# Scatter steps woven between the gather's column groups of a mixture-of-experts stage, with the transposes of the hidden rows behind the second group

### Which function is being tuned?

```python
def expert_block(args):
    xb, e = args
    return (jax.nn.silu(xb @ w_gate[e]) * (xb @ w_up[e])) @ w_down[e]

xs = x_pad[slot_tok].reshape(n_blocks, MOE_BLOCK, d)
ys = lax.map(expert_block, (xs, block_eid)).reshape(n_slots, d)
y = jnp.zeros((n_tok + 1, d), f32).at[slot_tok].add(ys.astype(f32) * slot_w[:, None])[:n_tok]
```

### What was edited?

In the loop, each of the 8 scatter steps of the pair before goes ahead of one of the 8 column groups of the next pair's gather. `turn` comes straight behind `gate_up` and waits for the SiLU instead of the finished hidden rows. `turn_hidden` stands behind the second column group. ScalarE copies the hidden rows ahead of the turned S. VectorE weighs first, and then adds four scatter steps, stores half of the gathered rows, adds four, stores the other half. The first pair has no scatter to weave; the last has no gather, and keeps its scatter in one piece, behind `turn_hidden`.

```diff
-    def gather(self, pe, sg, g):
+    def gather(self, pe, sg, g, scattered=None, hidden=None):
...
         pe.wait_ge(sg.chosen, g + 1)
+        if scattered is not None:
+            self.scatter_ready(pe, sg, scattered)
         for half in range(2):
             bank = k.banks[half]
             for a in range(4):
                 c = 4 * half + a
+                if scattered is not None:
+                    self.scatter_one(pe, sg, scattered, c)
...
-            mm.then_inc(sg.x_full, 1)
+                if a == 3:
+                    mm.then_inc(sg.x_full, 1)
+                if c == 1 and hidden is not None:
+                    self.turn_hidden(pe, sg, hidden)
...
         pe.wait_ge(sg.gated, 2 * g + 2)
-        pe.wait_ge(sg.hid, g + 1)
+        pe.wait_ge(sg.silu, g + 1)
...
+    def scatter_ready(self, pe, sg, g):
         pe.wait_ge(sg.turn_stored, g + 1)
         pe.wait_ge(sg.y_low, 2 * g + 2)
+
+    def scatter_one(self, pe, sg, g, j):
+
+        k = self.k
+        i, n = j // 2, j % 2
+        pe.wait_ge(sg.sc_added, 8 * g + j + 1)
+        pe.matmul(k.banks[6 + n], self.turned[:, i, :], self.y[:, 0, n, :], start=True, stop=False)
+        pe.matmul(k.banks[6 + n], self.turned[:, i, :], self.y[:, 1, n, :], start=False,
+                  stop=True).then_inc(sg.sc_full, 1)
...
             self.gate_up(pe, sg, g, wait, w, alone, free_first=not first)
-            if not first:
+            self.turn(pe, sg, g)
+            if last:
+                self.turn_hidden(pe, sg, g)
                 self.scatter(pe, sg, g - 1)
-            self.turn(pe, sg, g)
-            self.turn_hidden(pe, sg, g)
-            if not last:
-                self.gather(pe, sg, g + 1)
+            else:
+                self.gather(pe, sg, g + 1, None if first else g - 1, g)
             self.down(pe, sg, g, wait, w, alone)
...
             self.silu(act, sg, g, alone)
+            self.store_hidden(act, sg, g, alone)
             self.store_turned(act, sg, g, alone)
-            self.store_hidden(act, sg, g, alone)
             self.store_down(act, sg, g)
...
             self.hidden(dve, sg, g)
-            if not first:
-                self.add_scattered(dve, sg, g - 1)
             if not last:
                 self.weigh(dve, sg, g + 1, pair + 1)
-                self.store_gathered(dve, sg, g + 1)
+            for half in range(2):
+                if not first:
+                    self.add_scattered(dve, sg, g - 1, range(4 * half, 4 * half + 4))
+                if not last:
+                    self.store_gathered(dve, sg, g + 1, (half,))
             self.rest_of_down(dve, sg, g)
```

More of the change, by code:

```diff
@@ L903, in down, with scatter, store_gathered @@
             mm.then_inc(sg.y_full, 1)
-    def scatter(self, pe, sg, g):
-        k = self.k
+    def scatter_ready(self, pe, sg, g):
         pe.wait_ge(sg.turn_stored, g + 1)
         pe.wait_ge(sg.y_low, 2 * g + 2)
-        for j in range(8):
[L910 to L916, removed]
+    def scatter_one(self, pe, sg, g, j):
[5 more added lines that the diff above has]
+                  stop=True).then_inc(sg.sc_full, 1)
+    def scatter(self, pe, sg, g):
+        self.scatter_ready(pe, sg, g)
+        for j in range(8):
+            self.scatter_one(pe, sg, g, j)
+    def store_gathered(self, dve, sg, g, halves=range(2)):
         k = self.k
-        for half in range(2):
+        for half in halves:
             dve.wait_ge(sg.x_full, 2 * g + half + 1)
@@ L928, in hidden, with add_scattered @@
         dve.tensor_tensor(self.hidden_rows, self.hidden_rows, self.k.banks[3], ALU.mult).then_inc(sg.hid, 1)
-    def add_scattered(self, dve, sg, g):
+    def add_scattered(self, dve, sg, g, tiles=range(8)):
         k = self.k
-        for j in range(8):
+        for j in tiles:
             i, n = j // 2, j % 2
@@ L1080, in again @@
             self.silu(act, sm, g, alone=True)
+            self.store_hidden(act, sm, g, alone=True)
             self.store_turned(act, sm, g, alone=True)
-            self.store_hidden(act, sm, g, alone=True)
             self.store_down(act, sm, g)
```

### What does the profiler show before the change?

The page is one execution under the profiler, slowest core; times in us unless marked ns, Lnnn a source line. Parts: engine busy times, 40 slices in busy tenths (PEclk is TensorE's granted clock), DMA queues, the critical chain, the costliest instruction groups (busy, mean ns, idle before and its releaser), DMA issues.

```text
span 2765.8 us, 30860 instructions
## 1 busy us (share of the span) xinstructions
PE 2561.3 (93%) x12528; PEld 1370.6 (50%) x12528; DVE 859.6 (31%) x1543; ACT 530.5 (19%) x1050; POOL 250.6 (9%) x193
## 2 busy tenths in 40 slices
PE   7999899997999999978899899999999799999996
PEld 3445445544444444434874585454654354444443
DVE  2243410213222233245543562062111322222233
ACT  1121200212111111133221321191011201111111
POOL 0013200002000000002540452000000200000000
PEclk9999999998999999999999899999999899999998
DMA  4210203113999999830002001002302179999994
GB/s 204 92 61 31 107 32 150 61 40 161 381 383 386 386 386 386 360 132 36 1 31 81 11 1 61 31 1 107 152 31 91 61 290 378 373 385 386 386 386 185
DMA packets 35713, 498.12 MB, mean 180 GB/s; under 512 B 3888, under 2 KB 3888, under 8 KB 5808
## 3 DMA queue, kind: packets, MB, share of 16 engines
q1 hardware_dynamic: 34944, 494.35, 43.8%
q0 software_dynamic: 688, 2.62, 0.2%
HBM read 494.86 MB, written 2.10 MB: 180 GB/s over the span
## 4 chain that ended last, share of the span: by engine, by line
PE 86%; DVE 8%; ACT 3%; issue 2%; POOL 1%; DMA 0%; PEldq 0%; DVEq 0%; PEld 0%; ACTq 0%; POOLq 0%
PE bank L882 16%; PE bank L657 10%; PE bank L901 8%; PE bank L1961 8%; PE bank L841 6%; PE bank L1413 6%; PE bank L2045 4%; PE bank L435 4%; PE bank L1971 3%; PE bank L912 3%; DVE h L939 2%; PE bank L420 2%; PE bank L461 2%; PE bank L1465 2%; PE bank L913 1%
## 5 line engine op out<-in xcount | busy, mean ns | idle before, releaser
L882 PE MATMUL bank<-weights,arena 128*64 128x512 f32 x2048 | 445.0, 592 | 1.6 <-DVE arena L920 1.6
L882 PEld LDWEIGHTS bank<-weights,arena 128*64 128x64 f32 x2048 | 146.9, 137 | 293.1 <-issue 291.2
L657 PE MATMUL bank<-weights,arena 128*128 128x512 f32 x640 | 276.2, 593 | 3.4 <-ACT arena L532 1.4
L901 PE MATMUL bank<-weights,arena 128*64 128x512 f32 x1024 | 226.8, 595 | 2.7 <-ACT arena L963 2.7
L1961 PE MATMUL bank<-arena,weights 128*128 128x512 f32 x512 | 225.5, 596 | 0.8 <-DVE arena L2467 0.8
L657 PEld LDWEIGHTS bank<-weights,arena 128*128 128x128 f32 x640 | 121.3, 190 | 155.7 <-issue 150.2
L841 PE MATMUL bank<-arena 128*128 128x128 bf16 x3072 | 181.0, 221 | 6.3 <-DVE arena L811 6.3
L841 PEld LDWEIGHTS bank<-arena 128*128 128x128 bf16 x3072 | 178.3, 99 | 6.9 <-issue 6.5
L939 DVE TENSOR_TENSOR h<-h,bank 128x512 f32<-128x512 f32 x256 | 164.7, 685 | 24.9 <-PE bank L913 23.4
L1413 PE MATMUL bank<-arena,weights 128*128 128x512 f32 x384 | 167.2, 593 | 1.1 <-DVE arena L333 1.1
L1961 PEld LDWEIGHTS bank<-arena,weights 128*128 128x128 f32 x512 | 96.1, 191 | 114.5 <-issue 113.4
(11 more groups left out here) (367 smaller groups left out, 2885.0 us busy)
## 6 DMA issues: line engine op xcount, KB each, us to landing
weights<-in_moe_w_gate SPq DMA_DIRECT2D x64, 2048.0 KB, 11.3
weights<-in_moe_w_up SPq DMA_DIRECT2D x64, 2048.0 KB, 11.0
weights<-in_moe_w_down SPq DMA_DIRECT2D x64, 2048.0 KB, 11.0
weights<-in_od_w_in SPq DMA_DIRECT2D x11, 2048.0 KB, 8.1
weights<-in_ev_w_in SPq DMA_DIRECT2D x8, 2048.0 KB, 18.0
weights<-in_xa_wk SPq DMA_DIRECT2D x4, 2048.0 KB, 9.2
weights<-in_xa_wq SPq DMA_DIRECT2D x4, 2048.0 KB, 11.7
weights<-in_xa_wv SPq DMA_DIRECT2D x4, 2048.0 KB, 15.6
```

The source lines that it names most:

```text
L657: mm = pe.matmul(bank, t[:, i * P:(i + 1) * P], w[:, c % 4, n * 512:(n + 1) * 512], start=c == 0, stop=c == len(tiles) - 1)
L882: mm = pe.matmul(bank[e * CAP:(e + 1) * CAP, :], self.xsT[:, c, e * CAP:(e + 1) * CAP], wt[:, c, :], start=c == 0, stop=c == KD - 1)
L901: mm = pe.matmul(k.banks[4 + n][e * CAP:(e + 1) * CAP, :], self.hT[:, m, e * CAP:(e + 1) * CAP], wt[:, m, n * 512:(n + 1) * 512], start=m ...
```

### How long did it take before?

| what | value |
|---|---|
| time, median of 3 runs | 2768.23 us (2767.67 to 2770.01) |
| the profiled execution | 2767.66 us, span 2765.8 us |
| TensorE busy in the span | 2561.3 us (93%) |
| VectorE busy in the span | 859.6 us (31%) |
| L912 and L913, the scatter's two products | 124.3 us and 101.4 us, x256 each |
| L939, VectorE's add of a scatter step | x256, mean 685 ns; 24.9 us idle before it |
| L912's weight loads | x256, mean 186 ns; idle before them 94.9 us behind L939 |
| L841, the gather's products | 181.0 us, x3072 |

### Faster or slower?

The edit saved 1.7% of the run time.

| | before | after |
|---|---|---|
| median of the runs | 2768.81 us (2767.67 to 2770.01, 4 runs) | 2721.41 us (2720.14 to 2721.53, 4 runs) |
| span of the profiled execution | 2765.8 us | 2719.5 us |
| ratio after to before | | 0.9828, 95% interval 0.9811 to 0.9845 |
| VectorE's adds: idle before them | 24.9 us | 102.7 us |
| the scatter's products and their adds | L912, L913, L939 | L921, L922, L953 |

What follows compares the result with a forecast made beforehand. TensorE was taken to set the expert loop's pace. Saved waits of 2.2 us less 1.05 us, put at 1.15 to 1.3 us a turn, over 14 turns in two layers, plus the end pairs, made 38 us: 2730 us, range 2714 to 2748.

Steps and rivals of the forecast that it cites:

- The waits go entirely: In the loop's scatter: a step every 1.1 us outlasts an add of about 0.69 us, so 2.2 us of waits go.
- The hidden rows are ready in time: In the woven gather: the hidden rows are ready before the second column group ends; no size given.
- The cost of changing between products: In the woven scatter: a 0.19 us weight load can't hide under a 0.056 us gather product; 1.05 us a turn back.
- The weights don't stop it: In the loop: weights fill 30.2 us, under a new turn of about 31.6 us; this limits the gain to some 75 us.
- The first and last pairs: At the first and last pairs of each layer: small waits go, about 1.5 us a layer.
- The strongest way to slower: In the woven loop: 16 product changes drain TensorE's pipeline, 0.3 us each, adding 4.8 us a turn, about 2840 us; slower 0.03.

### Why was the prediction right, and the term that was off?

**The main cause.** TensorE sets the pace of the expert loop. Before the change it stood still within the scatter, because each PSUM bank had to be added out by VectorE before its next use, and there are only two banks for it. Eight steps took 5.89 us a turn, where 16 products 0.23 us apart need 3.70 us. The change puts gather products, which need no such bank, into these 2.2 us. The turn fell from 32.82 to 31.26 us and the kernel from 2768.81 to 2721.41 us. With the changed order kept, but the scatter in one piece ahead of the gather again, the turn was 32.76 us and the kernel took 2763.0 us. With the old order and VectorE's adds cut to half their columns, which leaves half of every result out of the sum, each round trip of a bank shrank by what the add lost (0.27 us), and the kernel took 2736.03 us. Both runs point at the waits for the adds: the first leaves no room for the earlier request of weights as the source of the turn's gain, the second none for a slowness of TensorE's own.

**The waits go entirely: right.** The prediction had a scatter step every 1.1 us, with an add of 0.69 us beneath it. Measured is a step every 1.21 us, and no add on the chain of a turn.

**The hidden rows are ready in time: right.** The transposes behind the second column group start without a wait. With them put straight behind `turn`, the kernel took 2737.43 us, 16 us more: some 0.36 us of waiting a turn and a slower start of the transposes (0.66 against 0.45 us), for a turn of 31.80 us. About 1 us of the 16 is a fall of the granted clock in one stage.

**The cost of changing between products: the term that was mis-sized.** The prediction charged 0.13 us for each of 8 steps, 1.05 us a turn, by taking a weight load of 0.19 us minus the 0.056 us gather product in front of it, under which the load could not hide. Measured is 0.60 us a turn (10.10 us in all, minus 3.70 for the scatter's products, 5.36 for the gather and 0.44 for the transposes), 0.075 us a step. So the gain estimated at 1.15 to 1.3 us a turn came out at 1.56 us: 2.19 us of waits, minus 0.60, plus 0.06 us at the transposes, minus 0.09 us at `turn`. The sum 2.2 - 1.05 gives only the 1.15; no term was named that leads to 1.3. Over 28 turns the difference is 7 to 11 us, which covers the 9 us between the predicted 2730 and the measured 2721.41. The 0.19 us duration of one load says too much: in the trace after, the two loads of a scatter step, 0.19 us each, start 0.11 us apart, so they overlap. Nor does the delay stand where it was charged: the first scatter product starts on time behind the gather, and the second comes 0.32 us after it instead of 0.23 us. With two scatter steps and two column groups alternating, so with half the changes, the turn fell to 30.95 us and the kernel to 2714.08 us. This shows that the cost belongs to each change; that the load itself is the cause of it was only argued and stays open.

The Trainium skill, TensorE: Matmul & The Clock Gate, section "Back-to-back issue gap", gives about 81 ns a product for a stream of loads and products of 128 columns, and 131 ns for 512 columns. This trace disagrees on both: the 96 gather products take 5.36 us, 56 ns each, every one with its own load, and the scatter's products of 512 columns start 230 ns apart. The section's figures for a product by itself, about 56 and 216 ns, lie nearer. The measurement decides; as an estimate by the page's 131 ns, the removable wait would have been larger, 5.89 - 16 x 0.131 = 3.8 us.

**The weights don't stop it: right.** The prediction's floor was 0.92 x 32.82 = 30.2 us a turn. The kernel after runs at a DMA share of 0.97 and does not wait. The variant with half the changes came down to 30.95 us at a share of 0.98, still without a wait; by its own share its floor, an estimate, is 0.98 x 30.95 = 30.3 us, some 0.6 us lower. The earlier request for the up projection's weights was no source of the turn's gain: the kernel with the scatter in one piece kept it and stood at 32.76 us.

**The first and last pairs: right in kind.** 1.5 us a layer were forecast for small waits that go there, and 2.0 us came. Of these, 1.7 us came with the scatter in one piece too, so they belong to the new order and not to the weave.

**The strongest way to slower did not come.** It was feared that TensorE's pipeline would run empty at each of 16 changes, for 0.3 us each; no row stood behind that figure. Of the two kinds of change, the one back to the gather costs nothing that can be seen (0.23 us from the last scatter product, as within the scatter), and the other 0.075 us.

### What carries over to other kernels?

Where an engine bounces between two banks that another engine must empty, compare the round trip on one bank (here 1.51 us for 0.92 us of products) with the work: the difference can be filled by any products that need other banks and are ready at that time. The Trainium skill, Perfetto Trace Analysis, section "Optimization Strategies", advises optimizing the engine for which TensorE waits. The runs agree that this helps (adds of half the columns, which leave half the sums out, took 32 us away), but filling the wait by another order brought 47 us with the adds as they were. When a filler is taken out of its old place, look at what it used to cover there (here the hidden rows, 16 us), and weave no finer than the partner's time demands, since each change of products has its price.

### What did the runs show of the hardware?

In the variant with two scatter steps and two column groups alternating, TensorE's granted clock fell during the last scatter of the first mixture stage. Its busy times (stretch, length, then TensorE, weight loads, VectorE, ScalarE, GpSimd, granted clock, DMA share, GB/s):

```profile
1150.00:1153.00 3.00, 1.77 (x10) 0.31 (x6) 0.47 (x1) 0.69 (x1) 0.00 (x0) 1.00 0.00 0
1153.00:1155.00 2.00, 1.29 (x5) 0.80 (x5) 1.16 (x3) 0.00 (x0) 0.00 (x0) 0.92 0.01 4
1155.00:1156.00 1.00, 1.00 (x3) 0.81 (x4) 0.41 (x1) 0.00 (x0) 0.00 (x0) 0.50 0.00 0
1156.00:1157.00 1.00, 1.00 (x4) 0.35 (x2) 0.70 (x2) 0.00 (x0) 0.00 (x0) 0.50 0.00 0
1157.00:1158.00 1.00, 1.00 (x3) 0.65 (x4) 0.67 (x1) 0.00 (x0) 0.00 (x0) 0.50 0.00 0
```

The clock went from its level of 2.4 GHz to 1.2 GHz for about 3 us, after TensorE had stood idle for 1.62 us ahead of this scatter and then waited for adds within it, and scatter products took 0.63 us instead of 0.40 us. That stage's last part, from the last `gate_up` product to the last scatter product, was 1.0 us longer than in the kernel after (22.7 against 21.7 us), which stands idle for the same 1.62 us in that place and kept a clock of 1.00 there. The same fall, with the same 1.0 us, came in the second mixture stage of this execution, and in the second stage alone (granted clock 0.54 from 2713 to 2715 us) of the kernel that turns the hidden rows before the weave. In the first stage of that kernel the clock did not fall. What decides it is open.
